# Scaling the first map's probabilities of the grouped heads on VectorE in place of GpSimd

### What does this kernel compute?

```python
def gqa_attend(q, k, v):
    s = jnp.einsum('bqkgd,btkd->bkgqt', q * ATTN_SCALE, k).astype(jnp.float32)
    p = jax.nn.softmax(s, axis=-1).astype(v.dtype)
    return jnp.einsum('bkgqt,btkd->bqkgd', p, v)
```

### Which lines change?

VectorE still takes both reciprocals of a step. Behind the first it now waits for its own result and multiplies map 0 itself; then it waits for map 1's exponential and takes the second reciprocal. GpSimd multiplies map 1 alone. The counter on which the transposes wait is split into one for each map.

```diff
             def scale_probs(g, k0):
 
                 n = TOK if k0 == 0 else CTX
-                for m in range(2):
-                    s = 2 * (g % 2) + m
-                    c.step("recip")
-                    pool.wait_ge(S("recip"), c.at("recip"))
-                    nc.gpsimd.tensor_scalar(PR[:, s, 0:n], PR[:, s, 0:n], RL[:, s:s + 1], None, ALU.mult).then_inc(S("pg"), 1)
+                s = 2 * (g % 2) + 1
+                c.step("recip", 2)
+                pool.wait_ge(S("recip"), c.at("recip"))
+                nc.gpsimd.tensor_scalar(PR[:, s, 0:n], PR[:, s, 0:n], RL[:, s:s + 1], None, ALU.mult).then_inc(S("pg1"), 1)
...
-                    turn_probs((l, g, 0), 2 * (g % 2), k0, "pg" if j < 4 else "pn")
+                    turn_probs((l, g, 0), 2 * (g % 2), k0, "pg0" if j < 4 else "pn")
...
-                        turn_probs((l, g, 1), 2 * (g % 2) + 1, k0, "pg")
+                        turn_probs((l, g, 1), 2 * (g % 2) + 1, k0, "pg1")
...
             def gqa_probs(g, k0):
 
-                for m in range(2):
-                    s = 2 * (g % 2) + m
-                    dve.wait_ge(S("exp" if m else "exp0"), c.at("sc0"))
-                    nc.vector.reciprocal(RL[:, s:s + 1], L[:, s:s + 1]).then_inc(S("recip"), 1)
-                    c.step("recip")
+                n = TOK if k0 == 0 else CTX
+                s = 2 * (g % 2)
+                dve.wait_ge(S("exp0"), c.at("sc0"))
+                own("recip", nc.vector.reciprocal(RL[:, s:s + 1], L[:, s:s + 1]))
+                nc.vector.tensor_scalar(PR[:, s, 0:n], PR[:, s, 0:n], RL[:, s:s + 1], None, ALU.mult).then_inc(S("pg0"), 1)
+                dve.wait_ge(S("exp"), c.at("sc0"))
+                nc.vector.reciprocal(RL[:, s + 1:s + 2], L[:, s + 1:s + 2]).then_inc(S("recip"), 1)
+                c.step("recip")
```

### What does the profiler show before the change?

The page is one execution under the profiler, slowest core; times in us unless marked ns, Lnnn a source line. Parts: engine busy times, 40 slices in busy tenths (PEclk is TensorE's granted clock), DMA queues, the critical chain, the costliest instruction groups (busy, mean ns, idle before and its releaser), DMA issues.

```text
span 2363.8 us, 32869 instructions
## 1 busy us (share of the span) xinstructions
PE 2287.9 (97%) x12848; PEld 2071.6 (88%) x12848; DVE 1360.8 (58%) x2069; ACT 1016.8 (43%) x1992; POOL 853.2 (36%) x594
## 2 busy tenths in 40 slices
PE   6999999999999989999999999999999999999999
PEld 4888899999999989999999997778878877888887
DVE  5666677699967745654443346758889845111111
ACT  5666676642253252212212237767653354322222
POOL 2566221100034424353343236752220253544443
PEclk9999999999999999999999999999999999999999
DMA  6100111032224524433443331111103333332333
GB/s 262 45 28 28 36 40 42 28 101 87 64 75 137 171 63 134 125 116 125 125 126 116 108 99 54 37 36 46 54 28 107 103 98 103 107 98 95 97 95 97
DMA packets 134809, 208.96 MB, mean 88 GB/s; under 512 B 12544, under 2 KB 66048, under 8 KB 134400
## 3 DMA queue, kind: packets, MB, share of 16 engines
q1 hardware_dynamic: 134656, 206.86, 27.8%
HBM read 202.62 MB, written 4.19 MB: 87 GB/s over the span
## 4 chain that ended last, share of the span: by engine, by line
PE 80%; DVE 12%; ACT 4%; issue 2%; DMA 1%; POOL 1%; SPq 1%; DVEq 0%; ACTq 0%
PE acc L726 21%; PE acc L728 20%; PE acc L727 20%; DVE X L1871 5%; PE sco L927 3%; PE aux L726 3%; PE aux L727 3%; PE aux L728 3%; PE aux L940 3%; PE acc L962 2%; ACT M L1198 1%; DVE NM L1783 1%; DVE M L1737 1%; PE aux L905 1%; DVE RB L1737 1%
## 5 line engine op out<-in xcount | busy, mean ns | idle before, releaser
L618 POOL TENSOR_TENSOR WLO<-STG,WHI 128x512 fp32r<-128x512 f32 (+2 forms) x500 | 690.8, 1402 | 1395.0 <-ACT WHI L1194 1230.9
L726 PE MATMUL acc<-H,WHI 128*128 128x384 f32 (+2 forms) x1976 | 712.8, 361 | 17.1 <-DVE H L2036 8.7
L728 PE MATMUL acc<-H,WLO 128*128 128x384 f32 (+2 forms) x1976 | 694.6, 351 | 0.0
L727 PE MATMUL acc<-H,WHI 128*128 128x384 f32 (+2 forms) x1976 | 694.3, 351 | 0.0
L1194 ACT ACTIVATE WHI<-STG 128x512 fp32r<-128x512 f32 (+2 forms) x616 | 330.3, 585 | 391.7 <-PE acc L728 357.6
L726 PEld LDWEIGHTS acc<-H,WHI 128*128 128x128 f32 x1976 | 373.5, 189 | 49.1 <-issue 18.1
L728 PEld LDWEIGHTS acc<-H,WLO 128*128 128x128 f32 x1976 | 373.2, 189 | 25.2
L727 PEld LDWEIGHTS acc<-H,WHI 128*128 128x128 f32 x1976 | 374.0, 189 | 23.9 <-issue 0.2
L726 PE MATMUL acc<-RB,WHI 128*128 128x384 f32 (+1 forms) x816 | 288.6, 354 | 3.2 <-DVE RB L1737 1.5
L728 PE MATMUL acc<-RB,WLO 128*128 128x384 f32 (+1 forms) x816 | 287.6, 352 | 0.0
L727 PE MATMUL acc<-RB,WHI 128*128 128x384 f32 (+1 forms) x816 | 287.6, 352 | 0.0
(11 more groups left out here) (163 smaller groups left out, 2812.8 us busy)
## 6 DMA issues: line engine op xcount, KB each, us to landing
STG<-in_w_fi SPq DMA_DIRECT2D x176, 256.0 KB, 2.7
M<-in_w_mod SPq DMA_DIRECT2D x56, 512.0 KB, 4.5
STG<-in_w_in SPq DMA_DIRECT2D x104, 256.0 KB, 2.7
STG<-in_w_gate SPq DMA_DIRECT2D x96, 256.0 KB, 2.7
STG<-in_w_fo SPq DMA_DIRECT2D x64, 256.0 KB, 2.7
STG<-in_w_br SPq DMA_DIRECT2D x96, 128.0 KB, 2.1
FIRST<-in_w_mod SPq DMA_DIRECT2D x8, 1024.0 KB, 15.9
SOONB<-in_w_mod SPq DMA_DIRECT2D x16, 512.0 KB, 3.7
```

The costliest lines, as they stand in the source:

```text
L618: nc.gpsimd.tensor_tensor(WLO[:, s, a:a + w], STG[:, g, a:a + w], WHI[:, s, a:a + w].bitcast(F32), ALU.subtract).then_inc(S("w_split"), 1)
L726: nc.tensor.matmul(dst, lh, rh, start=first, stop=False)
L727: nc.tensor.matmul(dst, lh, rl, start=False, stop=False)
L728: return nc.tensor.matmul(dst, ll, rh, start=False, stop=last)
```

### How long did it take before?

| | before |
|---|---|
| profiled execution | 2365.65 us, span 2363.8 us |
| PE busy | 2287.9 us (97%) |
| DVE busy | 1360.8 us (58%) |
| ACT busy | 1016.8 us (43%) |
| POOL busy | 853.2 us (36%) |
| 76 to 280 us: PE, DVE, ACT, POOL busy of 204 us | 194.09, 126.85, 130.97, 113.22 us |
| 1450 to 1590 us: the same of 140 us | 130.42, 92.68, 93.57, 98.17 us |

### What happened to the run time?

The kernel needs nearly the same time, 0.29% more.

The changed kernel took 2371.94 us, the median of 19 runs (2368.21 to 2375.73), against 2365.72 us before (19 runs, 2361.14 to 2371.68): 6.2 us between the medians. The ratio is 1.0029 with a 95% interval of 1.0024 to 1.0035. The forecast was 2360 us, with a range of 2353 to 2366 us; the kernel became slower, not faster.

What follows compares the result with a forecast made beforehand. The prediction took TensorE to bound the grouped steps; 4 to 5 us won on the transposes' waits less 1 to 2 us lost on VectorE made about 3 us net, so 2360 us, with a range of 2353 to 2366 us.

Steps and rivals of the forecast that it cites:

- What the kernel is bound by: Grouped steps: TensorE bounds them, busy 194.09 of 204 us in the first layer's and 130.42 of 140 us in the second's.
- the scaling is not what it waits for long: Transposes, all 80 scalings: weight loads waited 6.5 us in 8 places, matmuls 1.7 us in 4; most of the lead is slack.
- at most 8.2 us can be won: Transposes' waits for GpSimd's scaling: at most 8.2 us to win, of which 4 to 5 us taken as won.
- VectorE's extra multiplications would slide its queue: VectorE: 40 added scalings, some 25 us, mostly fill waits; the second map's split slides 0.1 to 0.4 us; 1 to 2 lost.
- GpSimd's scaling costs only what the transposes wait for it: Grouped steps: GpSimd's scaling runs beside TensorE's work and costs only the transposes' waits for it, at most 8.2 us.
- the slower case: VectorE's queue ends all 40 steps, 0.3 us each, 12 us less the win: about 2374 us; slower by over 0.5%: chance 0.05.

### Why was the prediction wrong?

- **What the kernel is bound by: right.** TensorE sets the time of the grouped steps, and what counts is which wait it meets. That the scaling is not what it waits for long was right as well.
- **That at most 8.2 us can be won, of which 4 to 5 us would be: too large.** The 8.2 us add 6.5 us of idle weight loads to 1.7 us of idle matmuls, and all four waits of the matmuls stand ahead of transposes whose weight loads are counted too. At 1457.79 us of the trace of before the weight loads had been idle for 1.04 us, and the matmuls for 0.61 us of the same time. So the matmuls, which set the pace, waited 1.7 us for GpSimd's scaling by the profile, and some 0.9 us were won. In the first layer it was 0.7 us: from the score matmuls at 82.13 us to those at 256.18 us of the trace of before, the changed kernel took 171.90 us, and a kernel whose first layer is that of before took 172.59 us. (The trace of before itself took 174.05 us for that stretch; its granted clock was 0.50 from 108.4 to 111.6 us.) In the second layer it was 0.2 us ahead of the three pairs of heads that are told below. There the transposes at 1457.79 us, whose scaling now comes in time, met the next wait, for the PSUM banks that VectorE frees; before, and the same transposes after:

```profile
1457.79 0.87 PE L940 MATMUL aux<-K,M 128*128 128x128 f32 x6 [0.61 <-POOL M L629]
...
1454.47 0.92 PE L939 MATMUL aux<-K,M 128*128 128x128 f32 x6 [0.96 <-DVE RB L1736]
```

- **That VectorE's extra multiplications would slide its queue by 0.1 to 0.4 us a step, and lose 1 to 2 us: right in kind, somewhat too large, and not what made the kernel slower.** In the step from which it was worked out the split of the second transposed map did not slide at all. With GpSimd's weight split put back to its old place by fills that read nothing, all multiplications on VectorE, the first three pairs of heads of the second layer lost 0.24 us together and the last one 0.44 us, and the kernel was level with before (ratio 1.0008, 0.9998 to 1.0019).
- **The step that failed: that GpSimd's scaling costs only what the transposes wait for it.** It also sets when GpSimd's next instruction starts, here the split of a tile of the next projection's weights. With one scaling fewer ahead of it, that split started 0.73 us behind the shuffle of VectorE's query rotation and not 2.19 us behind it, and VectorE's next two multiplications, which like the split read two tensors of SBUF, took 1.80 and 1.77 us in place of 0.69 each. The split query comes out 2.1 us later, and TensorE waits that long, in part ahead of the step's transposes and the rest at the head of the next pair: three places of the second layer lost 2.1 us each, 6.3 us in all. This is the main cause of the 0.29%. It was shown from the other side as well: the kernel before, with nothing changed but three of GpSimd's scalings cut short, became 5.5 us slower (ratio 1.0025), though it did less work. The terms add up: 6.3 us lost there and 0.46 us at the last pair, less 0.9 us won, are 5.9 us, and at a mean granted clock of 0.994 the kernels are 6.0 us apart (2370.54 us, 5 runs, against 2364.55 us, 9 runs).
- **What the slower case was taken to be: wrong.** It was VectorE's queue ending every step, at 12 us. The loss stands at three steps of 40, and with VectorE's multiplications of map 0 taken out of the changed kernel altogether it was still 3.6 us slower than before (ratio 1.0018), since the weight split still came early.
- **The trace of before already showed the price.** In its first layer a weight split met one of the two multiplications of the query rotation at 103.6 us, which took 1.77 us there, against 0.69 us where no split ran beside it:

```profile
103.56 1.29 POOL L618 TENSOR_TENSOR WLO<-STG,WHI 128x512 fp32r<-128x512 f32 x1
...
103.63 1.77 DVE L1737 TENSOR_TENSOR M<-M,K 128x512 f32<-128x512 f32 x1
```

The mean of a group hides such a row; the largest duration of the group, or one look at where GpSimd's work would move, gives it away. At the first place of the second layer both sides of it were measured later: 1.80 and 1.77 us beside the split in the changed kernel, 0.69 and 0.68 us beside the fills, which read nothing.

### What carries over to other kernels?

Taking work off an engine moves what stands behind it in its queue. Before counting the gain, ask what that engine does next, where it will start, and which instructions of its neighbour it then meets: here 2.2 us of scaling on GpSimd had kept its weight split out of VectorE's way. Look at the largest duration of a group, not only at its mean: in the kernel before the group of the second rotary multiplication has a median of 0.69 us and a largest of 1.79 us, and its row of 1.77 us shown above was the price of a collision that the shift in time then brought about at three more places.

### What did the runs show of the hardware?

- **In these runs an instruction of GpSimd with one input held VectorE up only for a part of its length.** A one-input multiplication of 512 columns (1.49 us) lengthened a two-input multiplication of VectorE that started 0.04 us behind it by 0.43 us, one of 768 columns (2.14 us) by 0.65 us: about 0.84 ns a column in both. The two-input split of 512 columns (1.30 us where it came first) cost 1.11 us. It fits that, in the kernel before, the multiplications of the query rotation took 0.69 us though GpSimd's 2.21 us scaling, begun 0.77 us ahead of the first of them, ran on beside both.
- **Where the two-input split met two-input multiplications, both took longer.** In the changed kernel the two halves of the split started at 1463.18 and 1464.43 us, the two multiplications at 1463.22 and 1464.95 us. The second half took 1.74 us in place of 1.30, and both multiplications paid, 1.11 and 1.08 us. That they take turns is the author's reading of these times; what holds either back no run showed.
- **The time differed with TensorE's granted clock by as much as by this change.** In the trace of before the granted clock was 0.50 from 108.4 to 111.6 us and from 668.2 to 671.4 us, and the 8 us from 660.2 us on, in which the matmuls were busy for 4.70 us, had 1.00. The runs of the kernel before had a median of 2361.16 us at a mean granted clock of 0.996 (3 runs), 2364.55 us at 0.994 (9 runs) and 2371.38 us at 0.990 (2 runs). A difference of 0.3% is best read at equal clock, or in the stretch of the trace where it arises.
